# The low part's products moved to the end of a unit, with a wait of their own

## The chip, the cores and the metric

One core of a Trainium2 chip. The metric is device time in microseconds (us): the median of several executions, and beside it one profiled execution.

## The reference, cut to what matters

Two transformer blocks follow each other in float32, each two layers deep, on 256 tokens of width 1024 (the second block also carries 256 context tokens). All the large work is `h @ w`: input projections, output projections, and gated feed-forward networks.

```
for l in range(DEPTH):                       # block 1
    proj = rms_norm(x, norm1_g[l]) @ w_in[l]
    ...                                      # retention and stick-breaking attention
    x = x + concat([ret, sb]) @ w_out[l]
    h = rms_norm(x, norm2_g[l])
    x = x + (silu(h @ w_gate[l]) * (h @ w_up[l])) @ w_down[l]
...
for l in range(DEPTH):                       # block 2, x and context h alike
    x = ffn_sublayer(x, ...)                 # norm, gate and up, down
    ...                                      # ax @ w_in[l], three mixers, @ w_out[l]
    x = ffn_sublayer(x, ...)
```

## The kernel before, in words

**Three products for one.** Each float32 operand is split in two parts that TensorE can multiply at its fast rate: a high part (a rounded copy, type fp32r) and a low part (what the copy left over). A product `x @ w` is then three: high x by high w, high x by low w, low x by high w. For weights ScalarE makes the high part `whi` from `raw` (line 1058), and VectorE the low part `wlo` (line 1566); for activations ScalarE makes `xhi` (wide stage) or `ahi` (tall stage, line 1072), and after it VectorE makes `xlo` (lines 1631 and 1658) or `alo` (line 1789). So a low part is always later than its high part, and it comes from an engine that also has other work in a fixed order.

**Units.** Weights stream from memory in units of 128x1024 through a ring of four. A sub-layer ("sub", ten in all: retention mixer `ret` and `ffn` of block 1 for two layers, then `ffn`, `mix`, `ffn` of block 2 for two layers) has a wide stage (input projection, or gate and up) and a tall stage (output projection, or down). In the wide stage a unit holds two slices `k` of the contraction for one chunk of 512 columns; in the tall stage it holds one slice for all 1024 columns. Token tiles of 128 are dealt to two streams, LEAD and TRAIL; each stream makes its own pass over a unit. A pass has one or two tiles, so 6 or 12 matmuls (128x128 by 128x512).

**Orders written out by hand.** Every engine runs one fixed list. TensorE's list is what the change edits; the others stay. Several things sit inside it:

- `transposes_in` turns the normalised rows of the next sub-layer. For LEAD it comes before one of the last tall units of TRAIL; for TRAIL before unit 2 (block 1) or 3 (block 2) of the first wide chunk's LEAD pass. This stretch from one sub-layer to the next is called a turn here.
- In the `mix` wide stage, attention steps (`step2`) and transposes of heads (`turn_heads`, line 922) are put into a unit: most steps stand at its end, while head transposes, and the first of two steps of one unit, stand between its two slices `k`, where `for kk` has reached 1.
- At the start of each first-chunk pass TensorE waits for `xs_ready` (low part written), at the start of each tall pass for `a_split` (low part written), beside `w_split` for the weights. The semaphores `xhi_ready` and `a_hi_done`, which count the high parts one for one with these, exist already, and VectorE waits for them.
- In the tall stage's last unit, with two tiles, the last matmul of the first tile raises `y_ready`; ScalarE (`square_y`, line 1161) and VectorE (`add_y2`, line 1712) then read that tile. The last matmul of a pass raises `unit_done`.

Of the kernel before, what the change touches and what calls it, by code (L numbers as in the profile page):

```python
# [13 lines left out]
P = 128  # L14
D = 1024
KD = D // P
# [7 lines left out]
CH = 512  # L24
# [21 lines left out]
def across(s, c=1):  # L46

    return s["kind"] == "ffn" and s["tw"] == 4 and c > 0
# [7 lines left out]
def wide_tiles(s, c, st):  # L56

    if across(s, c):
        return []
    if s["kind"] == "mix" and s["tt"] == 2 and s["cols"][c] < 2:  # L60
        return s["tall"][0] + s["tall"][1] if st == TRAIL else []
    return s["wide"][st]
# [82 lines left out]
DONE, TAKEN, SHARE = progress()  # L145
# [85 lines left out]
def build(nc, a, out):  # L231
    ctx = ExitStack()
    with ctx:  # L233
# [12 lines left out]
        def sb(name, shape, dt=F32):  # L246
            return at(name, shape, dt, region(name, 4 * math.prod(shape[1:])))
# [3 lines left out]
        whi = sb("whi", [P, RING, UNIT], F32R)  # L251
        wlo = sb("wlo", [P, RING, UNIT], F32R)
        x = sb("x", [P, 4, D])
        ahi = sb("ahi", [P, 1024], F32R)
        alo = sb("alo", [P, 1024], F32R)
# [87 lines left out]
        def bank(b, lo=0, hi=BANK):  # L343
            return ps[:, BANK * b + lo:BANK * b + hi]

        def sem(name):
            return ctx.enter_context(nc.semaphore(name))
# [13 lines left out]
        a_hi_done = sem("a_hi_done")  # L361
        a_split = sem("a_split")
# [24 lines left out]
        xhi_ready = sem("xhi_ready")  # L387
        xs_ready = sem("xs_ready")
# [67 lines left out]
        def wide_bank(s, c, st, i):  # L456
            return 4 * st + (i if s["tw"] == 4 else c % 2)
# [4 lines left out]
        def tall_bank(st, i):  # L462
            return 4 * st + 2 * i
# [4 lines left out]
        def slots(s):  # L468
            return 4 if s["tt"] == 4 else 8
# [17 lines left out]
        def operand(s):  # L487
            return (xhi1, xlo1) if s["blk"] == 1 else (xhi, xlo)
# [88 lines left out]
        def _(pe):  # L577
# [3 lines left out]
            def mm(o, lhsT, rhs, start, stop):  # L581
                return nc.tensor.matmul(o, lhsT, rhs, start=start, stop=stop, skip_group_check=True)  # L582

            def before_the_end(s):

                return 2 if s["blk"] == 1 else 3
# [58 lines left out]
            def wide_pass(s, c, st):  # L645
                tiles = wide_tiles(s, c, st)
                nt = len(s["wide"][st])
                for u in range(4 if tiles else 0):
                    unit = s["u_wide"] + 4 * c + u
                    slot = unit % RING  # L650
                    if c == 0 and st == LEAD and u == before_the_end(s):
                        transposes_in(s, TRAIL)
                    pe.wait_ge(w_split, unit + 1)
                    if c == 0 or not wide_tiles(s, c - 1, st):

                        if nt == 2:
                            pe.wait_ge(xs_ready, s["xs0"][st] + 2 * u + 2)
                            if u == 0:
                                pe.wait_ge(f_ready, s["f0"][st] + 2)
                                pe.wait_ge(f_act, s["f_act0"][st] + 2)  # L660
                        elif u % 2 == 0:
                            pe.wait_ge(xs_ready, s["xs0"][st] + u // 2 + 1)
                    if u == 0 and c >= 1:
                        back = 1 if s["tw"] == 4 else 2
                        if c >= back:
                            pe.wait_ge(chunk_taken, LEAD4 + TAKEN[s["i"], c - back, st])
                    here = steps_in(s, c, 4 * st + u)
                    for kk in range(2):
                        if kk:
                            for j in here:  # L670
                                if j in TURNED[s["l"]]:
                                    turn_heads(s, TURNED[s["l"]][j], j)
                            for j in here[:-1]:
                                step2(s, j)
                        k = 2 * u + kk
                        hi, lo = (w[:, slot, CH * kk:CH * kk + CH] for w in (whi, wlo))
                        for i, t in enumerate(tiles):
                            o = bank(wide_bank(s, c, st, i))
                            xh, xl = (v[:, k, P * t:P * t + P] for v in operand(s))
                            mm(o, xh, hi, k == 0, False)  # L680
                            mm(o, xh, lo, False, False)
                            last = mm(o, xl, hi, False, k == KD - 1)
                    last.then_inc(unit_done, 1)
                    if st == TRAIL:
                        modulation(unit)
                    if u == 1 and s["kind"] == "ffn":
                        if st == TRAIL:
                            gate_transposes(s, c, LEAD)
                        elif c:
                            gate_transposes(s, c - 1, TRAIL)  # L690
                    if s["kind"] == "ret":
                        attention1(s, c, 4 * st + u)
                    for j in here[-1:]:
                        step2(s, j)
# [41 lines left out]
            def tall_pass(s, nxt, g, st):  # L736
                tiles = s["tall"][st]
                w = P * len(tiles)
                group = s["groups"][g]
                if g == 0:  # L740
                    pe.wait_ge(chunk_taken, LEAD4 + TAKEN[s["i"], s["chunks"] - 1, st])
                    if across(s):
                        pe.wait_ge(pair_taken, s["pair0"] + 2 * s["chunks"] - 3 + st)
                    pe.wait_ge(mod_taken, sum(u < s["u_tall"] for u in COLS_AT))
                    if s["kind"] == "ret":

                        pe.wait_ge(mixT_dve, n["mixT"] + 1)
                        pe.wait_ge(mixT_act, n["mixT"] + 1)
                    if s["kind"] == "mix" and (s["tt"] == 4 or st == TRAIL):

                        there = 2 * (st + 1) if s["tt"] == 4 else 1
                        pe.wait_ge(mixT_dve, n["mixT"] + there)
                        pe.wait_ge(mixT_act, n["mixT"] + there)
                for k in group:
                    if s["kind"] == "ret" and g == 0 and st == TRAIL and k == 2:
                        mix_transposes1(s, (0, 1), 2)
                    if s["kind"] == "mix" and g == 0 and k == 2:
                        if s["tt"] == 4 and st == LEAD:
                            pe.wait_ge(mix_ready, n["mix"] + 4)
                            for pair, b in ((1, 4), (2, 5), (0, 6), (3, 7)):  # L760
                                mix_transposes2(TRAIL, pair, b)
                        if s["tt"] == 2 and st == TRAIL:
                            pe.wait_ge(mix_ready, n["mix"] + 4)
                            mix_transposes2(LEAD, 0, 2)
                            mix_transposes2(LEAD, 3, 3)
                    if nxt is not None and st == TRAIL and k == s["k"] - 4 + before_the_end(nxt):
                        transposes_in(nxt, LEAD)
                    unit = s["u_tall"] + k
                    slot, aslot = unit % RING, (SHARE[unit, st] - s["a0"]) % slots(s)
                    pe.wait_ge(w_split, unit + 1)  # L770
                    pe.wait_ge(a_split, SHARE[unit, st] + 1)
                    final = k == s["k"] - 1
                    for i, t in enumerate(tiles):
                        ah, al = (v[:, w * aslot + P * i:w * aslot + P * i + P] for v in (ahi, alo))
                        for h in range(2):
                            hi, lo = (v[:, slot, CH * h:CH * h + CH] for v in (whi, wlo))
                            o = bank(tall_bank(st, i) + h)
                            mm(o, ah, hi, k == 0, False)
                            mm(o, ah, lo, False, False)
                            last = mm(o, al, hi, False, final)  # L780
                        if final and i < len(tiles) - 1:
                            last.then_inc(y_ready, 1)
                    last.then_inc(unit_done, 1)
                    if g == 0 and st == LEAD and s["kind"] == "ffn" and not across(s) and k == (0 if len(tiles) == 2 else 1):
                        gate_transposes(s, s["chunks"] - 1, TRAIL)
# [1694 lines left out]
```

## Time and profile before

| what | value |
|---|---|
| median of 3 executions | 2536.74 us (2536.23 to 2538.58) |
| profiled execution, its own time | 2536.75 us |
| its span | 2535.0 us |
| mean granted TensorE clock | 0.982 |
| TensorE matmul busy | 2431.3 us, 96% of the span |
| VectorE, ScalarE busy | 1143.5 us, 1023.9 us |

The profiled execution took as long as the median, and 1.75 us of it lie outside the span. Busy time counts the union of overlapping matmuls. A row's time is its start from the beginning of the span, the figure after it its duration; where a row stands for several instructions, the duration covers all of them. A bracket such as `[2.21 <-DVE alo L1789]` says how long the engine sat idle just before and what ended it.

### The profile page before, as it was taken

How to read it: one execution, taken by the hardware profiler on the slowest of the kernel's cores; microseconds unless marked ns; L12 is line 12 of the kernel's file. 1: busy time of each engine (PE TensorE's matmuls, PEld its weight loads, DVE VectorE, ACT ScalarE, POOL GpSimd, SP SyncE). 2: the span in 40 equal slices, each digit the busy share in tenths (PEclk: the TensorE clock that was granted, in tenths of full speed). 3: DMA queues.
4: the chain of work that ended last, by engine and by line, in shares of the span. 5: the costliest groups of instructions: out<-in, count | busy, mean ns of one | idle time of the engine just before them, and what ended most of it. 6: DMA issues, size and time to landing. Idle time of an engine off the chain costs nothing. (4 is left out here: it accounts for less than half of the span.)

```text
span 2535.0 us, 29153 instructions
## 1 busy us (share of the span) xinstructions
PE 2431.3 (96%) x11296; PEld 1913.5 (75%) x11296; DVE 1143.5 (45%) x1900; ACT 1023.9 (40%) x1765; POOL 166.9 (7%) x205
## 2 busy tenths in 40 slices
PE   8999999999999999999989999999999999997998
PEld 6766777766877778877667777887778887766777
DVE  5553465744552223453746222345322345365455
ACT  6443456534542222354635221234222234453544
POOL 1200003000010000022101000001000001400000
PEclk9999999999999999999989999999999999997999
DMA  5558654487545532332104444232533232312554
GB/s 210 186 203 294 233 177 139 133 302 274 187 137 187 178 125 85 99 110 67 58 10 142 174 166 173 93 109 74 177 123 100 83 102 81 117 63 71 175 187 145
DMA packets 118728, 364.34 MB, mean 144 GB/s; under 512 B 11072, under 2 KB 11712, under 8 KB 118592
## 3 DMA queue, kind: packets, MB, share of 16 engines
q1 hardware_dynamic: 116336, 355.62, 40.8%
q0 software_dynamic: 2256, 6.86, 1.1%
q8 instruction: 91, 1.49, 0.2%
q14 instruction: 45, 0.37, 0.0%
HBM read 361.35 MB, written 1.09 MB: 143 GB/s over the span
## 5 line engine op out<-in xcount | busy, mean ns | idle before, releaser
L1566 DVE TENSOR_TENSOR wlo<-raw,whi 128x1024 fp32r<-128x1024 f32 x524 | 644.1, 1234 | 729.2 <-ACT whi L1058 724.7
L1058 ACT CAST whi<-raw 128x1024 fp32r<-128x1024 f32 x524 | 548.7, 1050 | 619.8 <-PE ps L582 609.5
L582 PE MATMUL ps<-whi,xhi 128*128 128x512 f32 x1136 | 467.2, 411 | 12.8 <-DVE xlo L1658 5.3
L582 PE MATMUL ps<-whi,xlo 128*128 128x512 f32 x1136 | 447.4, 394 | 0.0
L582 PE MATMUL ps<-wlo,xhi 128*128 128x512 f32 x1136 | 446.6, 393 | 0.0
L582 PE MATMUL ps<-whi,ahi 128*128 128x512 f32 x952 | 376.1, 395 | 12.3 <-DVE alo L1789 7.7
L582 PE MATMUL ps<-xhi,whi 128*128 128x512 f32 x960 | 378.8, 395 | 0.0
L582 PE MATMUL ps<-xhi,wlo 128*128 128x512 f32 x960 | 373.8, 389 | 0.0
L582 PE MATMUL ps<-whi,alo 128*128 128x512 f32 x952 | 373.8, 393 | 0.0
L582 PE MATMUL ps<-wlo,ahi 128*128 128x512 f32 x952 | 373.6, 392 | 0.0
L582 PE MATMUL ps<-xlo,whi 128*128 128x512 f32 x960 | 373.6, 389 | 0.0
L582 PEld LDWEIGHTS ps<-whi,xhi 128*128 128x128 f32 x1136 | 216.0, 190 | 86.1 <-issue 34.6
L582 PEld LDWEIGHTS ps<-whi,xlo 128*128 128x128 f32 x1136 | 215.3, 189 | 48.1
L582 PEld LDWEIGHTS ps<-wlo,xhi 128*128 128x128 f32 x1136 | 216.2, 190 | 38.6
L582 PEld LDWEIGHTS ps<-xhi,whi 128*128 128x128 f32 x960 | 180.2, 188 | 67.8 <-issue 31.9
L582 PEld LDWEIGHTS ps<-whi,ahi 128*128 128x128 f32 x952 | 180.8, 190 | 52.9 <-issue 7.3
L582 PEld LDWEIGHTS ps<-whi,alo 128*128 128x128 f32 x952 | 180.5, 190 | 38.3
L582 PEld LDWEIGHTS ps<-xhi,wlo 128*128 128x128 f32 x960 | 180.2, 188 | 38.2
L582 PEld LDWEIGHTS ps<-wlo,ahi 128*128 128x128 f32 x952 | 180.7, 190 | 36.7
L582 PEld LDWEIGHTS ps<-xlo,whi 128*128 128x128 f32 x960 | 180.3, 188 | 35.8
L1072 ACT CAST ahi<-hid 128x128 fp32r<-128x128 f32 (+1 forms) x264 | 86.5, 351 | 222.9 <-PE ps L582 222.8
L2267 POOL TENSOR_TENSOR rstd<-ms,mhalf 128x1 f32<-128x1 f32 (+1 forms) x55 | 41.3, 751 | 1968.5 <-DVE ms L1716 1401.5
(161 smaller groups left out, 1686.3 us busy)
## 6 DMA issues: line engine op xcount, KB each, us to landing
raw<-in_w SPq DMA_DIRECT2D x524, 512.0 KB, 3.4
mraw<-in_w_mod SPq DMA_DIRECT2D x72, 1024.0 KB, 6.4
grow<-gains POOLq DMA_DIRECT2D x11, 512.0 KB, 5.7
x<-in_x SPq DMA_DIRECT2D x2, 512.0 KB, 5.1
x<-in_ctx SPq DMA_DIRECT2D x1, 1024.0 KB, 7.4
out<-x SPq DMA_DIRECT2D x2, 512.0 KB, 2.7
rmask<-in_rmask SPq DMA_DIRECT2D x1, 768.0 KB, 5.2
ws<-in_ws POOLq DMA_DIRECT2D x2, 256.0 KB, 6.3
```

Of the source, the lines that this page charges most:

```text
L582: return nc.tensor.matmul(o, lhsT, rhs, start=start, stop=stop, skip_group_check=True)
L1058: nc.scalar.copy(whi[:, slot, :], raw[:, slot, :]).then_inc(hi_done, 1)
L1072: nc.scalar.copy(ahi[:, w * aslot:w * aslot + w], src[:, row, P * tiles[0]:P * tiles[0] + w]).then_inc(a_hi_done, 1)
L1566: nc.vector.tensor_tensor(wlo[:, slot, :], raw[:, slot, :], whi[:, slot, :].bitcast(F32), ALU.subtract).then_inc(w_split, 1)
L2267: nc.gpsimd.tensor_tensor(rstd[:, m0:m], ms[:, m0:m], mhalf[:, m0:m], ALU.pow).then_inc(rstd_ready, 1)
```

## The change

In a pass over a unit, the matmuls with the operand's low part are taken out of their triples and put behind all others of the pass, for every tile and bank. The wait at the start of the pass is for the high part alone; the wait for the low part stands ahead of the moved matmuls. Number and shapes of matmuls stay. `across_pass` (the wide stage of `ffn` in block 2 with four tiles, after its first chunk) isn't touched.

```diff
                     pe.wait_ge(w_split, unit + 1)
-                    if c == 0 or not wide_tiles(s, c - 1, st):
+                    first = c == 0 or not wide_tiles(s, c - 1, st)
+                    if first:
                         if nt == 2:
-                            pe.wait_ge(xs_ready, s["xs0"][st] + 2 * u + 2)
+                            pe.wait_ge(xhi_ready, s["xs0"][st] + 2 * u + 2)
                             if u == 0:
                                 pe.wait_ge(f_ready, s["f0"][st] + 2)
                                 pe.wait_ge(f_act, s["f_act0"][st] + 2)
                         elif u % 2 == 0:
-                            pe.wait_ge(xs_ready, s["xs0"][st] + u // 2 + 1)
+                            pe.wait_ge(xhi_ready, s["xs0"][st] + u // 2 + 1)
...
                             mm(o, xh, hi, k == 0, False)
                             mm(o, xh, lo, False, False)
-                            last = mm(o, xl, hi, False, k == KD - 1)
+                    if first:
+                        if nt == 2:
+                            pe.wait_ge(xs_ready, s["xs0"][st] + 2 * u + 2)
+                        elif u % 2 == 0:
+                            pe.wait_ge(xs_ready, s["xs0"][st] + u // 2 + 1)
+                    for k in (2 * u, 2 * u + 1):
+                        hi = whi[:, slot, CH * (k % 2):CH * (k % 2) + CH]
+                        for i, t in enumerate(tiles):
+                            xl = operand(s)[1][:, k, P * t:P * t + P]
+                            last = mm(bank(wide_bank(s, c, st, i)), xl, hi, False, k == KD - 1)
...
                     pe.wait_ge(w_split, unit + 1)
-                    pe.wait_ge(a_split, SHARE[unit, st] + 1)
+                    pe.wait_ge(a_hi_done, SHARE[unit, st] + 1)
...
                             mm(o, ah, hi, k == 0, False)
                             mm(o, ah, lo, False, False)
-                            last = mm(o, al, hi, False, final)
+                    pe.wait_ge(a_split, SHARE[unit, st] + 1)
+                    for i, t in enumerate(tiles):
+                        al = alo[:, w * aslot + P * i:w * aslot + P * i + P]
+                        for h in range(2):
+                            last = mm(bank(tall_bank(st, i) + h), al, whi[:, slot, CH * h:CH * h + CH], False, final)
                         if final and i < len(tiles) - 1:
                             last.then_inc(y_ready, 1)
```

## Rows read from the trace of the kernel before

**Rows 1.** The page, busy time, its first entry for TensorE.

```profile
PE 2431.3 (96%) x11296; PEld 1913.5 (75%) x11296; DVE 1143.5 (45%) x1900; ACT 1023.9 (40%) x1765; POOL 166.9 (7%) x205
```

**Rows 2.** Waits of TensorE: us in total, times, longest.

```profile
PE ps L582 <- DVE alo L1789: 7.7, 4, 2.2
...
PE ps L582 <- DVE xlo L1658: 5.3, 6, 2.3
```

**Rows 3.** Timeline of TensorE, end of one tall pass and the whole next one.

```profile
1093.48 0.39 PE L582 MATMUL ps<-whi,alo 128*128 128x512 f32 x1
1093.71 0.39 PE L582 MATMUL ps<-whi,ahi 128*128 128x512 f32 x1
...
1096.20 0.39 PE L582 MATMUL ps<-whi,alo 128*128 128x512 f32 x1
```

**Rows 4.** Timelines of ScalarE, VectorE and TensorE, tall stage of the first `ret`.

```profile
114.77 0.49 ACT L1072 CAST ahi<-mixT 128x128 fp32r<-128x128 f32 x2
...
116.23 0.49 DVE L1789 TENSOR_TENSOR alo<-mixT,ahi 128x128 fp32r<-128x128 f32 x2
...
116.66 0.47 PE L582 MATMUL ps<-whi,ahi 128*128 128x512 f32 x1 [2.21 <-DVE alo L1789]
...
123.83 0.69 DVE L1968 TENSOR_TENSOR rows<-rows,proj 128x512 f32<-128x512 f32 x1
...
126.56 1.04 PE L895 MATMUL ps<-ident,rows 128*128 128x128 f32 x8
```

**Rows 5.** Stretches of TensorE: from:to, us, busy us (matmuls), granted clock.

```profile
118.00:119.00 1.00, 1.00 (x4) 0.50 0.63 156
...
149.00:152.00 3.00, 3.00 (x19) 1.00 0.70 262
```

**Rows 6.** Timelines of VectorE and TensorE, tall stage of the first `mix`.

```profile
1305.86 0.87 DVE L1989 TENSOR_SCALAR mixT<-ps,mixcol 128x256 f32<-128x256 f32 x2
...
1307.77 0.47 PE L582 MATMUL ps<-whi,ahi 128*128 128x512 f32 x1 [1.07 <-DVE alo L1789]
```

**Rows 7.** Timelines of ScalarE, VectorE and TensorE, tall stage of the last `mix`.

```profile
2290.68 1.69 ACT L1072 CAST ahi<-mixT 128x128 fp32r<-128x128 f32 x8
...
2298.19 1.71 DVE L1789 TENSOR_TENSOR alo<-mixT,ahi 128x128 fp32r<-128x128 f32 x8
...
2298.63 0.76 PE L582 MATMUL ps<-whi,ahi 128*128 128x512 f32 x1 [2.24 <-DVE alo L1789]
```

**Rows 8.** Timelines of ScalarE and TensorE, kernel's start, and the last turn's TRAIL pass.

```profile
9.96 0.62 ACT L1120 CAST xhi<-fbuf 128x512 fp32r<-128x512 f32 x1 [0.45 <-DVE fbuf L1677]
...
11.45 0.77 PE L582 MATMUL ps<-whi,xhi 128*128 128x512 f32 x1 [2.27 <-DVE xlo L1658]
...
2343.86 1.15 ACT L1120 CAST xhi<-fbuf 128x512 fp32r<-128x512 f32 x2
...
2345.36 0.47 PE L582 MATMUL ps<-whi,xhi 128*128 128x512 f32 x1 [1.09 <-DVE xlo L1658]
```

**Rows 9.** Timelines of VectorE and TensorE, first turn of block 1.

```profile
143.71 0.47 PE L582 MATMUL ps<-whi,xhi 128*128 128x512 f32 x1 [0.49 <-DVE xlo L1658]
...
147.49 1.22 DVE L1696 TENSOR_TENSOR x<-x,ps 128x1024 f32<-128x1024 f32 x1
...
148.75 1.09 PE L605 MATMUL ps<-ident,x 128*128 128x128 f32 x8 [2.06 <-DVE x L1696]
```

**Rows 10.** Timelines of VectorE and TensorE, head transposes inside units of both `mix`.

```profile
1232.19 0.35 DVE L2069 TENSOR_SCALAR rows<-ps,rden 128x128 f32<-128x128 f32 x1
...
1232.69 1.06 PE L922 MATMUL ps<-ident,proj 128*128 128x128 f32 x8
...
2217.61 0.88 PE L922 MATMUL ps<-ident,proj 128*128 128x128 f32 x6 [1.91 <-POOLq L2341]
```

**Rows 11.** Timelines of ScalarE and VectorE, reads of the first block-2 `ffn` output, LEAD and TRAIL.

```profile
1088.78 0.59 ACT L1161 ACTIVATE squares<-ps 128x512 f32<-128x512 f32 x1
...
1107.72 1.28 DVE L1712 TENSOR_TENSOR rows<-ps,grow 128x512 f32<-128x512 f32 x2
```

More of the change, by code:

```diff
@@ L678, in wide_pass @@
                             o = bank(wide_bank(s, c, st, i))
-                            xh, xl = (v[:, k, P * t:P * t + P] for v in operand(s))
+                            xh = operand(s)[0][:, k, P * t:P * t + P]
                             mm(o, xh, hi, k == 0, False)
                             mm(o, xh, lo, False, False)
-                            last = mm(o, xl, hi, False, k == KD - 1)
+                    if first:
[8 more added lines that the diff above has]
+                            last = mm(bank(wide_bank(s, c, st, i)), xl, hi, False, k == KD - 1)
                     last.then_inc(unit_done, 1)
@@ L770, in tall_pass @@
                     pe.wait_ge(w_split, unit + 1)
-                    pe.wait_ge(a_split, SHARE[unit, st] + 1)
+                    pe.wait_ge(a_hi_done, SHARE[unit, st] + 1)
                     final = k == s["k"] - 1
                     for i, t in enumerate(tiles):
-                        ah, al = (v[:, w * aslot + P * i:w * aslot + P * i + P] for v in (ahi, alo))
+                        ah = ahi[:, w * aslot + P * i:w * aslot + P * i + P]
                         for h in range(2):
```

## The prediction

> **What bounds the kernel now.** I read busy time first. Matmuls cover 96% of the span while VectorE and ScalarE are under half busy [rows 1], so time can only come from TensorE's idle, some 104 us (2535.0 - 2431.3), or from its pace. Then the list of TensorE's waits, to see how much idle ended on what the change releases. Four waits of 7.7 us ended on the low part `alo`, six of 5.3 us on `xlo` [rows 2]. These 13.0 us are all that a wait for the high part could remove directly. Third, pace: twelve matmuls of a pass start 2.49 us from first to last, 0.227 us each, and the first one after the boundary follows the last of the pass before at 0.23 us, although two waits stand there that had been met long ago [rows 3]. Last I went to each of the ten waits in the timelines, and to the engine that released it, since what matters is whether an earlier start survives to the next place where TensorE waits for another engine.
>
> **How much an early start can give.** A pass with one tile has 4 matmuls without the low part. When the high part is early and the low part stays where it is, these 4 are done inside the old stall, and only the last 2 follow the low part. So the gain is the smaller of the old wait and 4 x 0.227 = 0.9 us (8 matmuls with two tiles).
>
> **Tall stage of the two `ret`.** ScalarE's two high parts end at 114.77 + 0.49, the first thus at 115.0; VectorE's first low part is ready at about 116.5, and TensorE, idle since 114.45, starts at 116.66 [rows 4]. After the change four matmuls run from about 115.2 to 116.1 and the low ones start at 116.6: 0.9 us gained. The 2.21 us stall becomes two of 0.7 and 0.5 us. That matters for the clock: behind this stall it is granted at 0.50 (1.2 GHz instead of 2.4), four matmuls start in 1 us, and three such rows in a row, of which one is shown, cost 3 x 0.5 = 1.5 us [rows 5]. Short stalls probably keep it at 2.4 GHz. The sum of both is capped: the transposes at 126.56 need VectorE's rows, ready at 123.83 + 0.69 = 124.52 whatever TensorE does [rows 4], so at most 1.85 us. Between 0.9 and 1.85 I take 1.5, since the row itself had the slow stretch. The second `ret` repeats the first, with one of the four waits. Two of them: 3.0 us (1.8 to 3.7).
>
> **Tall stage of the first `mix`.** TensorE waits 1.07 us [rows 6], but the pass also needs `mixT`, done at 1305.86 + 0.87 = 1306.73. Start at 1306.85 instead of 1307.77: 0.9 us (0.9 to 1.0).
>
> **Tall stage of the last `mix`.** High parts are done by 2292.4, the low ones start at 2298.19, TensorE is idle from 2296.39 [rows 7]. Here the clock is down already: the first matmul's 0.76 us is against 0.47 elsewhere. At half clock a matmul takes twice 0.227 us, so four take 1.8 us and end at 2298.2, just before the first `alo` at 2298.4: 1.8 us gained, and up to 0.8 more if the clock returns sooner. I take 2.1 (1.7 to 2.6).
>
> **First units.** At the start `xhi` ends at 10.58, TensorE starts at 11.45: 0.7 us earlier, at the low clock worth half to all of it, 0.5. In the last turn's TRAIL pass the first of two `xhi` ends at 2344.44, TensorE starts at 2345.36: 0.75 us, taken as 0.7 [rows 8].
>
> **What is given back: the turns.** In the first turn of block 1 the LEAD pass starts 0.49 us late for `xlo`, but 5 us on TensorE stops 2.06 us for TRAIL's `x`, which VectorE adds at 147.49 after finishing its own list [rows 9]. TensorE isn't in that chain. It will start 0.49 us earlier and stop 2.55 us. The same holds at the other LEAD starts that wait for `xlo`, three of the six [rows 2]. Gain nothing, and a longer single stall may cost clock: 2.06 us left it at 1.00, 2.21 us took it down [rows 5]. One such loss is 1.5 us; I charge 0.4 us over all turns (0 to 4.5, three in block 1).
>
> **What is lost: head transposes.** They stand in the middle of a unit, formerly behind 6 of 12 matmuls, now behind 4 of 12. Where they wait for another engine, TensorE arrives 2 matmuls earlier, starts no sooner, and has 8 instead of 6 to do behind them: 2 x 0.227 = 0.45 us late at the next step. Two of twelve wait now: at 2217.61 for GpSimd, 1.91 us, and at 1232.69 for VectorE's row ending at 1232.54 [rows 10]. The step behind feeds a chain of softmax work that TensorE in turn waits for, so it stays: 0.9 us. The ten others have up to a few tenths of slack; 0.3 us for them (0 to 4.5). Of two steps in one unit the first comes sooner and the second no later, at no cost, because TensorE waits for the exponentials there. Together 1.2 us.
>
> **Costed at nothing.** The change adds 392 waits in the middle of passes (328 tall, 64 wide). Nearly all are met long before, and the boundary with two such waits costs 0.00 us [rows 3]. Behind each stand only low matmuls, whose readers come after `unit_done` anyway. `y_ready` comes 4 matmuls, 0.9 us, later. It is hidden: ScalarE reads LEAD's output only at 1088.78, when TensorE has finished that pass and gone on, and VectorE TRAIL's only at 1107.72, after its work for LEAD, 5 us behind the end of the tall stage [rows 11]. Without that cover it costs up to 0.9 us at each of 8 ends. By the Trainium skill (TensorE: Matmul & The Clock Gate, Step-by-step: what each phase is for) weight loads are pulled ahead of running matmuls, but matmuls keep program order. This speaks against a wait in mid pass, since a late one stops all behind it; by it the sum would stay as it is, for only the few late waits above. The trace agrees: no matmul with `ahi` starts before the `alo` ones ahead of it [rows 3].
>
> **The sum.** Gains 3.0 + 0.9 + 2.1 + 0.5 + 0.7 = 7.2 us; losses 0.4 + 1.2 = 1.6 us. Net 5.6 us. The profiled execution's own time, 2536.75, is that of the median, so 2536.74 - 5.6 = 2531.1 us. The bounds without clock losses: gains 8.7 and loss 0.9 give 2528.9; gains 5.5 (1.8 + 0.9 + 1.7 + 0.4 + 0.7) and losses 1.2 give 2532.4.
>
> **Rivals.**
> - *The clock gives nothing.* The slow stretches stay behind the shortened stalls. Gains 1.8 + 0.9 + 1.8 + 0.5 + 0.7 = 5.7, loss 1.6: 2532.6. For it: the clock's stretches move with what lay before, and only one execution was seen. Against: both stretches stand directly behind a long stall.
> - *The turns take it back.* All three longer stalls of block 1, and the one at 2217.61 (1.91 to 2.36 us), now cost the clock, 4 x 1.5 = 6.0 us in place of the 0.4. Time 2536.7. For it: 2.21 us did. Against: all four had not.
> - *Slower: a bubble at each new wait.* If a wait in mid pass keeps the next weights from being loaded ahead, the next matmul starts late. The nearest row is the first pair after a stall, 1307.77, whose long first matmul (0.47 against 0.39) [rows 6] gives 0.08 us: 392 x 0.08 = 31 us, 2562. It decides as soon as a bubble exceeds 5.6 / 392 = 0.014 us. Against: the boundary without one [rows 3].
> - *Slower: `y_ready` binds.* 8 x 0.9 = 7.3 us against 5.6: 2538.4. Against: [rows 11].
>
> **How the numbers follow.** About 0.2%, 5.1 us, is what a measurement of this kernel can tell from no change. Forecast 0.48, split at 2531.67 mostly to the faster side; no clock gain 0.22, mostly within; turns take it back 0.15, within; bubble 0.06 and `y_ready` 0.03, slower; other things 0.06. Faster by over 0.2%: 0.50; within: 0.41; slower: 0.09. The range reaches from a little below the best sum to the turns' case, 2528 to 2537; the forecast's own is 2529 to 2532.5.
>
> **What the next profile would show.** Waits on `alo` and `xlo` shrink to a few of 0.5 us; TensorE starts the tall stage of `ret` near 115.2 and its transposes come 0.9 to 1.85 us sooner; half clock is gone there; the stall at 148.75 grows to 2.5 us; the wait ahead of the head transposes grows by 0.45 us; boundaries and mid passes keep 0.23 us. I am wrong if pairs of matmuls around the new wait stand further apart, if stalls appear in the attention steps that I took as free, or if half clock shows up in new places.

## The result and the profile after

The changed kernel takes 2523.1 us (median of 5 runs, 2521.0 to 2527.4) against 2536.7 us for five runs of the kernel before on the same chip (2531.45 to 2538.58). The ratio is 0.9952, with a 95% interval from 0.9937 to 0.9966: about 12 us or 0.5% faster. Measured again (e5 below) the ratio was 0.9968 (0.9957 to 0.9980), about 8 us. The forecast was 2531.1 us with a range of 2528 to 2537. The direction was right, the size was not, and the time fell out of the range. The profiled execution took 2524.11 us for a span of 2522.3 us, 12.7 us less than the 2535.0 us before.

The page's entry for TensorE, which answers to [rows 1]:

```profile
PE 2422.9 (96%) x11296; PEld 1904.6 (76%) x11296; DVE 1143.0 (45%) x1900; ACT 1023.5 (41%) x1765; POOL 166.6 (7%) x205
```

The matmul count is unchanged, and TensorE's busy time fell by 8.4 us; its idle time fell only by 4.3 us, from 103.7 to 99.4. So the smaller part of the gain is idle time that went. The greater part is that the same matmuls ran faster. The waits of TensorE, us in total, times, longest:

```profile
PE ps L582 <- ACT xhi L1136: 2.4, 2, 1.5
...
PE ps L582 <- ACT ahi L1088: 1.8, 3, 0.8
PE ps L582 <- DVE alo L1805: 1.6, 3, 1.2
```

Of the 13.0 us of waits on a low part [rows 2], 1.6 us are left, and 4.2 us of waits on a high part are new. That is 7.2 us less, and the list can't say where the rest came from. The way to see it is to match the same instruction in both traces and follow the lead of the changed kernel along the span:

| place | before, us | after, us | lead, us |
|---|---|---|---|
| first product with the weights | 11.45 | 10.54 | 0.91 (0.48 behind the first chunk) |
| transposes in the tall stage, first `ret` | 126.56 | 124.06 | 2.50 |
| turn into the first `ffn`, TRAIL transposes | 148.75 | 146.33 | 2.42 |
| behind the turn at 365 | | | 0.95 |
| transposes in the tall stage, second `ret` | 474.84 | 471.91 | 2.93 |
| head transposes, first `mix` | 1232.69 | 1230.27 | 2.42 |
| last products of the first `mix` mixer | 1295.34 | 1293.54 | 1.80 |
| first tall matmul, first `mix` | 1307.77 | 1303.51 | 4.26 |
| head transposes, last `mix` | 2217.61 | 2214.02 | 3.59 |
| stall in the mixer of the last `mix` | 2282.72 | 2279.84 | 2.88 |
| transposes in its tall stage | 2308.69 | 2296.57 | **12.12** |
| last turn, transposes for TRAIL | 2340.39 | 2327.97 | 12.42 |
| end | 2535.0 | 2522.3 | 12.7 |

One stretch of 26 us gave 9.24 of the 12.7 us. Everything else together gave 3.5 us in this pair of profiles. That 3.5 us is not firm: of the second profiles of the two kernels (e9 and e5 below, spans 2533.7 and 2526.8 us), the changed one stands 3.1 us behind at the mixer's stall (2284.40 against 2281.30), gains the same 9.24 us in the stretch, and is 6.9 us ahead at the end.

The places of [rows 4] and [rows 5] after the change, tall stage of the first `ret` (start, us, then who released the wait):

```profile
114.69 0.47 PE L582 MATMUL ps<-whi,ahi 128*128 128x512 f32 x1 [0.76 <-ACT ahi L1088]
...
116.05 0.74 PE L582 MATMUL ps<-whi,alo 128*128 128x512 f32 x2 [0.19 <-DVE alo L1805]
...
124.06 1.09 PE L911 MATMUL ps<-ident,rows 128*128 128x128 f32 x8 [0.46 <-DVE rows L1984]
```

```profile
118.00:119.00 1.00, 1.00 (x6) 1.00 0.74 274
...
364.00:367.00 3.00, 3.00 (x8) 0.50 0.36 142
```

The four high matmuls fill the old stall, the low ones follow, and the clock stays at 1.00 where it was 0.50. The second row is the reverse: behind the stall that ends at 362.79 the clock went to half, which it had not done in the first profile before.

Neither is shown to be the work of the change. The kernel before, profiled again (e9), has the same 2.22 us stall in the first `ret` and keeps the clock at 1.00 behind it. Here is the stretch from the end of that stall to the transposes, in the first profile before, in e9 and after (from:to, us, busy us of TensorE with its matmuls, granted clock, DMA share, GB/s):

```profile
116.66:126.56 9.90, 9.90 (x37) 0.83 0.28 88
```

```profile
117.58:125.84 8.26, 8.26 (x37) 1.00 0.27 95
```

```profile
114.69:124.06 9.37, 8.71 (x36) 1.00 0.32 112
```

With the stall ahead of it that is 12.1, 10.5 and 10.1 us. So against e9 the new order gives 0.35 us at this place, and the other 1.6 us are a half clock that the old order had in two of its five profiles (before and e2; not in e3, e6 and e9), and in the second `ret` in one of five. None of the nine profiles with the new order has it, so the order may spare the clock at times, but that isn't shown. At 365 it is the other way round: of all profiles only the first one before is spared. The unlengthened stall of 2.06 to 2.08 us is followed by 3.4 us of half clock in e1, e3, e6 and e9.

Head transposes and the other waits, which answer to [rows 6] and [rows 8 to 10]:

```profile
10.54 0.76 PE L582 MATMUL ps<-whi,xhi 128*128 128x512 f32 x1 [1.54 <-ACT xhi L1136]
...
146.33 1.09 PE L605 MATMUL ps<-ident,x 128*128 128x128 f32 x8 [2.35 <-DVE x L1712]
...
1230.27 1.06 PE L938 MATMUL ps<-ident,proj 128*128 128x128 f32 x8 [0.51 <-DVE rows L2085]
...
1303.51 0.47 PE L582 MATMUL ps<-whi,ahi 128*128 128x512 f32 x1 [0.23 <-ACT ahi L1088]
...
2214.02 1.54 PE L938 MATMUL ps<-ident,proj 128*128 128x128 f32 x6 [2.33 <-POOLq L2357]
```

The new wait in mid pass, which answers to [rows 3]:

```profile
1093.74 0.39 PE L582 MATMUL ps<-whi,ahi 128*128 128x512 f32 x1
1093.97 0.39 PE L582 MATMUL ps<-wlo,ahi 128*128 128x512 f32 x1
1094.20 1.07 PE L582 MATMUL ps<-whi,alo 128*128 128x512 f32 x4
```

The low matmuls begin 0.23 us behind the last high one, as without the wait. Of the 328 such places in the tall stages all but four look like this; one has the spacing of half clock (0.43 us), and three waited (0.59, 0.59 and 1.55 us). They are the three waits on `alo` in the list above.

**The 26 us stretch.** It begins with a stall of 2.13 us that both kernels have, with nothing of the change in it: TensorE stands still while ScalarE loads a function table and applies it twice ahead of the copies that the transposes need; these end at 2282.62, 0.10 us before TensorE starts. (The list of waits names no releaser for it, only "issue".) From the kernel before:

```profile
2279.28 1.28 ACT L1261 ACT_TABLE_LOAD   x1
2280.57 1.08 ACT L1261 ACTIVATE proj<-ps 128x512 f32<-128x512 f32 x2
2281.54 1.08 ACT L1473 COPY wT<-ps 128x512 f32<-128x512 f32 x2
```

Here is TensorE in the kernel before (rows that were not needed for the prediction) from the stall to the first tall matmul:

```profile
2282.72 1.94 PE L964 MATMUL ps<-ident,prob 128*128 128x128 f32 x8 [2.13 <-issue]
2284.46 3.51 PE L582 MATMUL ps<-proj,wT 128*128 128x64 f32 x16
2287.76 1.91 PE L905 MATMUL ps<-ident,rows 128*128 128x128 f32 x8
2289.47 3.51 PE L582 MATMUL ps<-proj,wT 128*128 128x64 f32 x16
2292.78 3.62 PE L582 MATMUL ps<-proj,ws 128*128 128x64 f32 x16
```

and the same five groups with the start of the tall stage in the changed kernel, for [rows 7]:

```profile
2279.84 1.06 PE L980 MATMUL ps<-ident,prob 128*128 128x128 f32 x8 [2.13 <-issue]
2280.74 1.90 PE L582 MATMUL ps<-proj,wT 128*128 128x64 f32 x16
2282.48 1.04 PE L921 MATMUL ps<-ident,rows 128*128 128x128 f32 x8
2283.36 1.90 PE L582 MATMUL ps<-proj,wT 128*128 128x64 f32 x16
2285.09 1.95 PE L582 MATMUL ps<-proj,ws 128*128 128x64 f32 x16
2286.85 0.48 PE L582 MATMUL ps<-whi,ahi 128*128 128x512 f32 x1
...
2289.18 0.73 PE L582 MATMUL ps<-whi,alo 128*128 128x512 f32 x2 [1.17 <-DVE alo L1805]
```

The same instructions, none of them touched by the diff, take 1.94, 3.51, 1.91, 3.51 and 3.62 us before and 1.06, 1.90, 1.04, 1.90 and 1.95 us after. The stretches show why (from:to, us, busy us of TensorE with its matmuls, granted clock, DMA share, GB/s); before, then after:

```profile
2282.72:2308.69 25.97, 23.73 (x100) 0.62 0.01 2
```

```profile
2279.84:2296.57 16.73, 15.56 (x100) 1.00 0.01 2
```

Before, the clock's records show half clock (1.2 GHz) for 20.5 us from 2281.9 on. After, it stays at 2.4 GHz.

Over the whole span the mean clock was 0.98174 before and 0.98619 after. Time lost to it is (1 - 0.98174) x 2535.0 = 46.3 us against (1 - 0.98619) x 2522.3 = 34.8 us: 11.5 of the 12.7 us. By the Trainium skill (TensorE: Matmul & The Clock Gate, Terms) the penalty of a gated clock is about the throttled time times the share of pulses left out, half here. The trace agrees: the span less half of the half-clock time recorded in it (92.6 and 69.7 us) is 2488.7 us before and 2487.5 us after. It holds to some 2 us: e9, the kernel before once more, gives 2490.7 us.

### The profile page after: what moved, and what is told of

Read it like the earlier page. It is cut to its first block and busy times, and to the rows that moved or that the text cites. A ratio compares the mean times of both kernels' runs of the same rounds, so it can differ in the third digit from the quotient of the medians.

```text
span 2522.3 us, 29153 instructions
## 1 busy us (share of the span) xinstructions
PE 2422.9 (96%) x11296; PEld 1904.6 (76%) x11296; DVE 1143.0 (45%) x1900; ACT 1023.5 (41%) x1765; POOL 166.6 (7%) x205
## 5 line engine op out<-in xcount | busy, mean ns | idle before, releaser
L582 PE MATMUL ps<-whi,xlo 128*128 128x512 f32 x1136 | 338.3, 393 | 0.0
L582 PE MATMUL ps<-whi,alo 128*128 128x512 f32 x952 | 270.5, 391 | 1.6 <-DVE alo L1805 1.6
```

## The experiments

Two theories were put against each other. **A**: most of the 9.2 us is the clock, which after the mixer's stall stays up or goes down according to the moment at which the stall comes; the order matters there only because it moved that moment. **B**: the new order of the tall stage in the last `mix` is what gave the 9 us. In each profile the same stretch is measured: from the end of the mixer's 2.13 us stall to the eight transposes inside the tall stage. Its rows below have the columns of the two above.

**Noise first (e9).** The kernel before was run once more as if it were an experiment.

> The kernel before once more, for a second profile of it. Theory A: the stall of the last `mix` mixer ends about 31.5 us after the half clock that follows 2247, as in the kernel before and in e1, and 20.5 us of half clock follow it, so that from the stall's end to the transposes in the tall stage it takes about 26.0 us; where the stall comes a us later, as in e2 and e3, it takes 21.0 us. Rival: the length of that stretch has nothing to do with where the stall comes.

```profile
2281.30:2307.29 25.99, 23.76 (x100) 0.62 0.01 2
```

Measured: 2530.6 us (8 runs), ratio to itself 0.9988 (0.9978 to 0.9999). So two programs that are the same can stand 0.12% apart, and ratios nearer to each other than that are not read below. The profile repeats the first one: 25.99 us, 20.5 us of half clock, with the stall's end 31.5 us after the previous half clock ended, as in the first profile.

**Each half of the change alone (e1, e2).** The diff's part in `tall_pass` only, and its part in `wide_pass` only.

> The kernel before with the tall_pass edit alone. Both theories: the tall stages of the two `ret` give about 2.0 us each, the first `mix` 0.8, so a lead of some 4 to 5 us at the stall in the last `mix` mixer (2282.72 before). Theory A (the 9.25 us that the changed kernel gained from 2282.72 to 2313.25 are mostly the TensorE clock not falling after that stall, and whether it falls depends on the moment at which the stall comes): the stretch gains either about 2 us (half clock after the stall, as before) or about 9, and the median is 2530 or 2523 accordingly; the records of the granted clock decide which. Rival B (the new order in the last `mix` tall stage gives the 9 us by itself): the stretch gains about 9 in every case, the median is 2523, and this needs no change of the clock ahead of the first tall matmul.

> The kernel before with the wide_pass edit alone. Prediction's terms for it: start 0.5 and last turn 0.7 gained, head transposes 0.9 lost, turns' clock 0.4 to 4.5 lost: 2536 to 2540. Theory A: that holds only if the stall in the last `mix` mixer again meets half clock; if the shifted moment spares it, about 6.5 us more are gained (2530) although no tall pass is changed. Rival B: nothing is gained in the last `mix` mixer and its tall stage, 2536 to 2538.

e1, the tall part:

```profile
2279.16:2304.25 25.09, 24.76 (x101) 0.61 0.00 1
```

e2, the wide part:

```profile
2286.46:2307.45 20.99, 18.75 (x100) 0.84 0.01 2
```

Times: e1 2531.0 us, ratio 0.9992 (0.9983 to 1.0); e2 2528.7 us, ratio 0.9984 (0.9975 to 0.9993); the kernel before 2533.4 us. This is the sharpest pair against B. With the new tall order and the clock down, the stretch takes 25.09 us instead of 25.97: the order saves 0.88 us. The second pass of the tall stage does start 1.78 us sooner behind the mixer's stall (16.83 us against 18.61), which is the four high matmuls at half clock that were forecast, but the half clock then lasts just as long behind that stall (to 19.8 and 19.7 us), so the work that moved forward ran at half clock and half of the gain is lost again. With the *old* tall order it takes 20.99 us, 5.0 us less, since the clock went down for only two stretches of 3.4 us. In e1 the stall ends 31.4 us after the previous half clock, as in the kernel before; in e2 32.4 us.

**The moment moved by hand (e3, e4).** In e3 the kernel before gets more work: one score product is done once more, 25 us ahead of the stall in the mixer of the last `mix`, so that the stall comes 0.53 us later. In e4 the changed kernel does it five times more.

```
-                    for m in range(2):
+                    for m in [0] * (1 if l == 1 and j == 8 else 0) + [0, 1]:
```

> [...] Theory A: the clock stays at full speed from there to the tall stage, and the kernel with MORE work is about 6 us faster: 2530.5. Rival B (the order of the tall stage is what saved the time): 0.5 us slower than before, 2537.2.

> The changed kernel with the same score matmul done five times more, about 2.65 us of extra work ahead of the stall, which puts the stall back to about where it stood in the kernel before (2282.5 against 2282.72). Theory A: half clock from about 2282 to 2302 returns and takes 6.5 us beside the 2.65: about 2532.3. Rival B: 2.65 slower than the changed kernel, 2525.8.

e3:

```profile
2275.55:2296.50 20.95, 18.71 (x101) 0.84 0.00 1
```

e4:

```profile
2289.29:2307.67 18.38, 17.23 (x100) 0.91 0.00 1
```

e3 with more work is faster: 2528.8 us, ratio 0.9982 (0.9973 to 0.9992), and its stretch is 5.0 us shorter than before with the order unchanged. The clock did not stay up, as A had said, but went down for 3.4 us twice; the stall ended 32.4 us after the previous half clock. By the ratio alone e3 stands little further from 1 than e9 did (0.9988). The mean clock of the single executions separates them: 0.985 or more in 11 of 12 of e3, at most 0.984 in all 35 of the kernel before. e4 took 2534.9 us, ratio 1.0011 (1.0002 to 1.002), 11.5 us over the changed kernel in e5 for 2.65 us of work. A had said 2532.3 with the 20.5 us of half clock back, and B 2525.8. Both missed. The profiled execution, 2534.9 us itself, has 3.4 us of half clock behind the stall, not 20.5, and loses 1.65 us in the stretch. Against the profile of the changed kernel it is 10.8 us longer, with 86.8 us of half clock instead of 69.7, worth 8.5 us: 27.3 us of it in the mixer of the first `mix` instead of 17.1, which lies ahead of the added work and which e5, without it, has too, and 3.4 us that begin at 2275.7, ahead of the stall, which e5 doesn't have. So e4 shows that the clock depends on more than the position of this one stall, and doesn't confirm A.

**The changed kernel again (e5), and the stall filled (e6, e7).** For e6 (the kernel before) and e7 (the changed one) eight products of the identity with itself are put into the stall, into a bank that nobody reads:

```
                 for j in steps_left(s):
+                    fillers = {(1, 13): 8}.get((l, j), 0)
...
+                    for _ in range(fillers):
+                        mm(bank((7, 2)[l], 256, 384), ident[:, :], ident[:, :], True, True)
                     step2(s, j)
```

> The changed kernel once more, for its distribution beside before and the others on one chip. The before's runs spread over 8 us (2528.95 to 2537.01) in one program, and the mean clock of a run falls as its time rises. Theory A (the order saves about 1 to 4 us of PE time by itself, the rest is half-clock time that the stalls call up or not): median 2523 to 2526, and the sum of the parts, tall alone (-2.4) and wide alone (-4.7), need not be the whole. Rival B (the last `mix` order alone): the same median, but the stretch from the mixer stall to the TRAIL half always gains 9 us.

> The kernel before with 8 idle-time products of the identity with itself (128 by 128, about 1.6 us, result unused) put into the 2.13 us stall of the last `mix` mixer. Theory A: TensorE does not stand idle there, the half clock of 2281.9 to 2302.4 goes in most runs, and the kernel gains up to 6.5 us with the order unchanged: 2527 to 2531. Rival B: no gain (2533), or a loss up to 1.6 where the products reach past the stall.

> The changed kernel with the same 8 products in the same stall. Theory A: its stall already costs little clock in most runs, so 0 to 2 us are gained, and what is left between this and e6 is what the order saves without the clock of the last mixer: 3 to 6 us. Rival B: the difference between this and e6 stays the 9 to 12 us of after against before.

| kernel | median, us | ratio to before (95%) | mean clock of the runs |
|---|---|---|---|
| before | 2532.0 (22 runs) | | 0.983 |
| e5, changed | 2523.4 (6) | 0.9968 (0.9957 to 0.9980) | 0.987 |
| e6, before, filled | 2525.5 (11) | 0.9982 (0.9973 to 0.9991) | 0.986 |
| e7, changed, filled | 2521.6 (5) | 0.9960 (0.9948 to 0.9973) | 0.988 |

The filled stall, as e6 shows it, and then its stretch:

```profile
2275.39 2.00 PE L582 MATMUL ps<-ident 128*128 128x128 f32 x16
2277.68 1.06 PE L964 MATMUL ps<-ident,prob 128*128 128x128 f32 x8 [0.29 <-issue]
```

```profile
2277.68:2296.99 19.31, 17.07 (x101) 0.91 0.01 1
```

and the stretches of e5 and e7:

```profile
2284.40:2301.15 16.75, 15.58 (x101) 1.00 0.01 1
```

```profile
2277.55:2294.30 16.75, 15.58 (x101) 1.00 0.00 1
```

The stall falls from 2.13 to 0.29 us, the small products run at full clock, and the kernel before gains 0.18%, 4.6 us by the ratio, with the order unchanged. Every one of its 11 executions had a mean clock of 0.985 or more, every one of the 22 of the kernel before 0.984 or less. B had no gain for it. What is left between e6 and e7 in the stretch, 19.31 - 16.75 = 2.56 us, is what the order is worth there at full clock: 0.88 us of early start, and 3.4 us of half clock, worth 1.7 us, that follows the old order's 2.24 us wait on `alo`. Over the whole kernel e6 and e7 stand 0.22% apart, 5.6 us (3.9 us by the medians). That this is near the forecast of the change is chance: the intervals leave some 4 us either way, and the parts of the forecast did not come out as its sum had them.

**A smaller change that loses (e11, e12).** The wide stage keeps the new order only in units that wait for the operand (`first`), the others go back to high, low, high. This was meant to give back the loss at the head transposes. e12 adds the eight products of e7.

```
+                            if not first:
+                                xl = operand(s)[1][:, k, P * t:P * t + P]
+                                last = mm(o, xl, hi, False, k == KD - 1)
...
-                    for k in (2 * u, 2 * u + 1):
+                    for k in (2 * u, 2 * u + 1) if first else ():
```

> The changed kernel with the new order in the wide stage only in the chunks whose units wait for the operand (the first of each half); the others go back to high, low, high. By the order alone this gives back the 0.45 us that each of two head transposes lost (about 1 us: 2522.5). Theory A: it also takes away the delay of about 1 us between 2247 and the mixer stall that e2 and e3 showed to spare the clock, so it may lose up to 7 us instead: 2523 to 2530, as e1 with its 20.5 us of half clock. Rival (only the order counts): 2522.5.

> e11 with the 8 products of e7 in the stall of the last `mix` mixer. Theory A: the half clock there is gone whatever the moment of the stall, and the kernel is as fast as e7 or 1 us faster: 2520 to 2522. Rival: as e11.

e11, then e12:

```profile
2275.98:2301.05 25.07, 24.74 (x101) 0.61 0.01 2
```

```profile
2276.82:2293.56 16.74, 15.57 (x100) 1.00 0.01 2
```

e11 took 2528.9 us (11 runs), ratio 0.9983 (0.9975 to 0.9992), e12 2522.5 us (5 runs), ratio 0.9955 (0.9943 to 0.9968), measured side by side. Removing a loss of some 1 us cost about 4 us against e5 by the ratios (5.4 by the medians), for the stall again ended 31.4 us after the previous half clock and the 20.5 us came back. Eight products without use then gave 0.28%, 7.1 us. In e11 and e12 the step behind the stall begins at the same distance from the previous half clock (31.44 and 31.46 us), and the order is the same: they differ only in whether TensorE stands idle ahead of it. Theory A had both, e12 to within 0.5 us of its range, and B would have e11 and e12 alike.

**The other mixer (e8, e10).** The first `mix` has a stall of 4.61 us on ScalarE's projection and 17 to 27 us of half clock behind it, so the same cure was tried: in e8 twenty identity products ahead of the step, in e10 the four transposes that stand before the stall done nine times over.

> The changed kernel with the 8 products in the last `mix` and 20 (about 4.1 us) in the 4.61 us stall of the first `mix` mixer (1277.09), which half clock followed from 1275.0 to 1288.7 and again from 1295.5. Theory A: that stretch runs at full clock and the small products of 1278 to 1293 take half as long: 4 to 7 us faster than e7, near 2518. Rival: the half clock there is due to the small products themselves and not to the stall: same as e7.

> The changed kernel with the 8 products of e7 in the last `mix`, and in the first `mix` the four transposes ahead of the 4.61 us stall done nine times over (same result, about 3.5 us more of them, all inside the stall and ahead of nobody). Theory A: the half clock after 1275 (17 to 27 us of it in the records) mostly goes and the kernel is 3 to 7 us faster than e7: 2515 to 2519. Rival: transposes do not keep the clock up, or the small products behind the stall lower it by themselves: 2521.6 as e7.

e8:

```profile
1276.32 6.13 PE L582 MATMUL ps<-ident 128*128 128x128 f32 x40 [3.19 <-DVE rows L2094]
1282.38 1.13 PE L582 MATMUL ps<-kT,qT 64*128 64x512 f32 x4
```

e10:

```profile
1276.66 0.66 PE L980 MATMUL ps<-ident,prob 128*128 128x128 f32 x4 [1.12 <-ACT proj L1282]
...
1291.09 2.33 PE L582 MATMUL ps<-proj,ws 128*128 128x64 f32 x16 [1.50 <-DVE proj L2032]
```

e8 took 2527.4 us, ratio 0.9980 (0.9972 to 0.9989): slower than e7. Its products had to wait 3.19 us for VectorE to free their bank, then ran past the stall and held up the score products behind them. e10 took 2522.3 us, ratio 0.9956 (0.9942 to 0.9969), the same as e7. Its fillers fit, and the half clock in this mixer fell from 17.1 us (e7) to 10.2 us, but VectorE is late further on (1.50 us) and takes some of that back. The expectation of 4 to 7 us was wrong: VectorE's 1.50 us stand on TensorE's path there. How much of the missing gain that explains is not shown.

## Why the prediction was wrong, step by step

- **First units: 0.5 and 0.7 us.** Measured 0.48 us at the start. The last TRAIL pass gained 0.28 us (lead 12.42 to 12.70): TensorE started as early as expected, but at half clock.
- **Tall stage of the two `ret`: 1.5 us each (0.9 to 1.85).** Measured 2.0 us each, but mostly by the luck of the profile that the forecast was read from. Against e9, whose stall brings no half clock, it is 0.35 us, as VectorE's rows hold the transposes up (0.46 us of waiting after the change). The forecast took the half clock behind the stall as part of the kernel; it is there in two of five profiles of the old order. The cap is also off: [rows 4] give 126.56 - 124.52 = 2.04 us, not 1.85, and TensorE started 0.06 us behind VectorE's row. And the (x4) of [rows 5] counts the matmuls that run in that 1 us; two start in it.
- **First `mix`: 0.9 us.** Measured 0.84 us for the start. Another 1.6 us came from the mixer ahead of it, whose half clock ended earlier; the forecast had nothing there, and e5, the same program as after, has 27.3 us of half clock in that mixer instead of 17.1.
- **Turns: absorbed, 0.4 us (0 to 4.5) for the clock.** The start's lead was absorbed as described, with the stall at 2.35 us instead of 2.06. In one of three turns of block 1 half clock cost 1.55 us, the price that was given for one, but the same half clock follows the short stall in e1, e3, e6 and e9, so it isn't shown to come from the longer one. The forecast set 2.06 us (clock stays) against 2.21 us (clock falls). In the same trace 2.04 us at 69.97 were followed by half clock, and 2.24 us at 419.84 were not: the length of a stall doesn't sort them. At two turns of block 2 the lead fell by 1.24 us and rose by 1.07, which no term had.
- **Head transposes: 1.2 us.** 0.44 us at 1230.27 and 0.45 us at 2214.02, as worked out. At 2214.02 half clock also came, which the kernel before had after 2247 instead: about even. Behind the longer wait it stands in four of seven profiles (after, e4, e5, e10; not e2, e7, e8), behind the old 1.9 us in none.
- **Costed at nothing.** The 392 waits in mid pass and the later `y_ready` cost nothing that can be seen; both slower rivals are out. The rival in which the clock gives nothing is out in the last `mix`; in the two `ret` it is not, for there the clock's share was the first profile's. Of the four stalls that were to take it back two were followed by half clock (365 and 2214), the first also in unchanged kernels, the second without net loss.
- **The step that failed: the tall stage of the last `mix`, "1.8 us gained, and up to 0.8 more if the clock returns sooner", taken as 2.1.** Measured 9.24 us. The order itself gives 0.88 us where the half clock stays (e1 against before), half of the 1.8 us: the forecast let the moved matmuls keep all they gained, while the half clock ended no sooner. It gives 2.56 us with the mixer at full clock (e6 against e7). The larger miss stands one line further up in the same rows: [rows 7] show the first matmul at 0.76 us, and the text says "here the clock is down already". The forecast took that as given, asked only how the new order lives with it, and never looked at where the half clock began and what had called it up. It began 17 us earlier behind a stall that the change doesn't touch, and it is worth some 8 us in that stretch (25.09 us in e1 against 16.75 in e5), 5.0 us of which went with a shift of 1 us (before against e2 and e3), and all of it where the stall was filled (e7, e12) or the half clock at 2247 was replaced by one at 2214 (after, e5). The range was built from bounds of single terms and the possible *loss* of clock in known stalls; a *gain* of clock from a stall that merely moves was in no case. All other steps together were forecast at 3.5 us and came to 3.5 us. That is luck: its parts differ and cancel, and in the second pair of profiles (e9, e5) the same steps come to -2.3 us.

What stays open: why a stall that ends 31.4 to 31.5 us after the previous half clock brings 20.5 us of it (before, e9, e1, e11), one at 32.4 us two stretches of 3.4 us (e2, e3), one at 62.7 or 62.8 us none (after, e5), and one at 10.2 us a stretch of 3.4 us (e4). The runs show that it is so, each but the last twice or more, not why, and the distance to the previous half clock is a description, not a shown cause. Runs of one program differ by up to 8 us (2528.7 to 2537.1 in 21 runs of the kernel before), so a single profile shows one draw: the profile of e3 is its fastest execution (2523.7 us), those of e2, e5 and e9 are their slowest or nearly so (2534.5, 2528.7, 2535.5 us).

## What to carry to other kernels

Ahead of forecasting a small reordering, list every stretch of half clock with the stall that it follows, whether or not the change touches it, and count what would happen if each came or went: here one of them was worth more than all that the edit did by itself. Take more than one profile of the kernel before: a second one would have shown that the half clock in the `ret` stages, part of the forecast's gain there, comes and goes. Fill a TensorE stall of some 2 us that ends in small products with idle products in a free bank, if they fit; this makes the kernel insensitive to its moment (e12 against e11: 7.1 us), while fillers that wait or overrun cost more than they give (e8). The fastest kernels here are those with the new order and this stall filled (e7, e10 and e12, ratios 0.9955 to 0.9960), which the ratios can't tell apart; their lead over the changed kernel alone (0.9968) is about what two equal programs differ by.

## What the hardware showed that was not expected

Half clock can last while TensorE is busy. In the last `mix` mixer the same row of small products and transposes ran wholly at 1.00 (after, e5, e7, e12), or at 0.50 without a gap until the wait on `alo`; before, from the stall on:

```profile
2283.00:2287.00 4.00, 4.00 (x21) 0.50 0.02 4
2287.00:2295.00 8.00, 8.00 (x40) 0.50 0.00 1
2295.00:2302.00 7.00, 4.76 (x15) 0.50 0.00 0
```

It doesn't have to last: in e2 the same products ran at half clock for 3.4 us, without a gap as well, and the clock then rose among them:

```profile
2288.20:2291.60 3.40, 3.40 (x19) 0.51 0.00 0
2291.70:2296.00 4.30, 3.60 (x33) 1.00 0.01 2
```

Behind the stall at 2247 nine 512-column matmuls ran in the half clock before it rose at 2251.2; the half clock of the mixer rose only at 2302.4, in the tall stage. And more work went with a faster kernel: 0.53 us of it with 0.18% (e3), eight products of no use with 0.28% (e12 against e11).
